# Block inverses of the delta-rule chain by one square applied three times, in place of repeated squaring

## The chip, the cores and the metric

The kernel runs as one program on the 8 NeuronCores of one Trainium2 chip (two dies of four cores). The time is that of the slowest core, in microseconds (us). The kernel before took 1099.77 us, the median of 3 runs (1098.69 to 1101.8 us). Each core has TensorE (PE, matrix products), VectorE (DVE), ScalarE (ACT), GpSimd (POOL) and a sync engine (SP) whose queue issues the loads of the weights, all in one order.

## The reference

One inference step of a one-layer decoder in float32: a prompt group (1 x 256 tokens) and a sample group (8 x 8 tokens) share the weights. Three branches (RWKV-7 time mixing, a causal spatial gate, a memory cross-attention) are merged by gates, then comes a gated MLP with a causal convolution. The change lies in the first branch, in the recurrence over tokens of each of the 16 heads (head size 64):

```python
def step(S, inp):
    r_t, w_t, k_t, v_t, av_t, bv_t = inp
    sa = jnp.einsum('bhvk,bhk->bhv', S, av_t)
    S = S * w_t[:, :, None, :] + sa[..., None] * bv_t[:, :, None, :] + v_t[..., None] * k_t[:, :, None, :]
    return S, jnp.einsum('bhvk,bhk->bhv', S, r_t)
```

Every step multiplies the state by "decay plus a rank-one term". Over a chunk of 64 tokens this is a triangular 64 x 64 system of equations, so that a chunk is computed with matrix products and the inverse of "identity minus a strictly triangular matrix".

## The kernel before

**Work per core.** Each core owns 32 prompt tokens and one row of 8 sample tokens, but runs the recurrence over all tokens up to its own: a frame of 320 columns, 5 chunks of 64. Heads go in pairs (8 pairs, `j` = 0 to 7), one head on partitions 0 to 63 and one on 64 to 127. A "chunk product" here is one 64 x 64 by 64 x 64 product for both heads of a pair; the profile shows it as 4 matrix instructions of the form 64x64 (2 heads, each in 2 instructions).

**The chain of a pair.** In a pair's chain, `A` and `B` are the two orientations of the product of the keys; masks split them into the part inside blocks of 8 tokens (`t_ad`, `t_bd`) and the part between blocks (`t_bo`). A strictly triangular 8 x 8 block has eighth power zero, so its inverse is (1 + A)(1 + A^2)(1 + A^4): `A2` and `B2` are the squares in both orientations, `B4` the fourth power, `RT1` and `RT2` multiply the running inverse `t_rt`. The same is then done over the 8 blocks of a chunk: `Q`, `QT`, then `Q2`, `QT2`, then `QT4`, applied to the columns `z` (`Z0`, `Z1`, `Z2`, `Z3`). `G` and `S0` then begin the states of the chunks, and the tail (`S1`, `S2`, `S3`, `X`, `y`, `mean`, `var`) carries them on and makes the heads' outputs; `heads_out` writes `heads_t`.

**How a step is handed on.** Each step of the chain (a "ring" step) is computed by PE into one of three PSUM banks in turn (4, 5, 6) and taken from there by DVE or ACT (`TAKEN_BY`: "d" or "a"), which form its operands. PE waits for what a step needs (`needs`), and, for the bank, until the step three places before has been taken. Tail steps and transposes ("turns") share bank 7 in the same way.

**What sets the order.** `plan()` writes one list of events, and every engine walks it in order. `SEGMENTS` gives for each pair the groups of ring steps, the tail step of the previous pair that goes with each, and a weight; `PREPARE_AFTER` gives what is prepared of the next pair behind each group (among it `z`, `za`, `ssq`, which are ring steps too), `TURN_AFTER` the transposes on DVE. Between two groups PE is given products of the weight stream (`own`, `frame`, `branch`, `query_w`, `score`) as fill, so much as the group's weight is of the sum of weights, by a small table of costs (`frame` 0.9 us a step, `own` 0.88 us, or 1.75 us in the gating value tile, which needs a second product). In pairs 0 to 6 all the fill of a pair is spent before the next pair begins; pair 7 keeps 9 us of it for its own tail.

**The queue of loads.** Weights come in units of 1 MB into 8 slots. SP's queue issues the units in order, each when PE has used up the unit that held its slot. Six more slots come into play late: the units 121, 123, 124 to 126 and 129 go into memory that the chain has left, and three of them wait until `heads_out` of the last pair (`heads_done`, line 600). All later units are queued behind that wait.

## Time and profile before

| | kernel before |
|---|---|
| median of 3 runs | 1099.77 us (1098.69 to 1101.8) |
| the profiled execution | 1097.19 us; its longest span 1095.4 us (core 3); spans of the cores 1086.0 to 1095.4 us |
| PE busy | 907.1 us (83% of the span), 7220 matrix instructions |
| DVE, ACT, POOL busy | 374.2 us (34%), 191.9 us (18%), 37.7 us (3%) |
| memory traffic | 319.17 MB, mean 291 GB/s |
| chunk products inside the chain (L708, 64x64 from and to the work area) | 2240 instructions, 85.9 us busy |

How to read it: "busy" is the time in which an instruction of the engine was under way. The page cuts the span into 40 equal slices and gives each engine's busy share of a slice in tenths. The chain of pairs 0 to 7 runs from 93 us to 564 us of the span; what follows is the rest of the merge and the MLP. An instruction's duration holds its way through the array, so that the pace of a row of matrix instructions is read from one group's start to the next group's start. In the last 530 us the loads run without a pause, at 309 to 344 GB/s in windows of 50 to 100 us.

### The profile page before, as it was taken

How to read it: one execution, taken by the hardware profiler on the slowest of the kernel's cores; microseconds unless marked ns; L12 is line 12 of the kernel's file. 1: busy time of each engine (PE TensorE's matmuls, PEld its weight loads, DVE VectorE, ACT ScalarE, POOL GpSimd, SP SyncE). 2: the span in 40 equal slices, each digit the busy share in tenths (PEclk: the TensorE clock that was granted, in tenths of full speed). 3: DMA queues.
4: the chain of work that ended last, by engine and by line, in shares of the span. 5: the costliest groups of instructions: out<-in, count | busy, mean ns of one | idle time of the engine just before them, and what ended most of it. 6: DMA issues, size and time to landing. Idle time of an engine off the chain costs nothing.

```text
span 1095.4 us, 17129 instructions; the slowest of 8 cores (1086.0 to 1095.4 us)
## 1 busy us (share of the span) xinstructions
PE 907.1 (83%) x7220; PEld 450.4 (41%) x7220; DVE 374.2 (34%) x914; ACT 191.9 (18%) x392; POOL 37.7 (3%) x76
## 2 busy tenths in 40 slices
PE   5998999899999999997999974876976766666665
PEld 2653654465657474754655421221621111111111
DVE  5264632435655474776632101011101110111012
ACT  3121312214141323232312001210000000000001
POOL 0000010000000000000000100000000000000010
PEclk9999999899999999998999998799999999999999
DMA  8969996339596979785869999999999999999996
GB/s 267 323 206 333 340 265 244 118 128 328 190 318 248 293 258 300 248 274 196 268 195 334 315 346 346 343 325 345 347 325 346 345 332 343 345 327 346 341 333 230
DMA packets 48428, 319.17 MB, mean 291 GB/s; under 512 B 6640, under 2 KB 8976, under 8 KB 11104
## 3 DMA queue, kind: packets, MB, share of 16 engines
q1 hardware_dynamic: 44448, 305.90, 82.8%
q0 software_dynamic: 3904, 12.17, 3.6%
q8 instruction: 58, 0.95, 0.4%
q14 instruction: 18, 0.15, 0.1%
HBM read 316.68 MB, written 1.37 MB: 290 GB/s over the span
## 4 chain that ended last, share of the span: by engine, by line
PE 54%; DMA 40%; DVE 3%; issue 1%; ACT 1%; SPq 0%; DVEq 0%; ACTq 0%
PE bank L692 19%; DMA weight_ring<-in_w_up 15%; PE bank L708 10%; DMA weight_ring<-in_w_down 10%; PE bank L893 8%; PE bank L899 5%; DMA rows_and_state<-in_w_out 3%; DMA ends_and_queries<-in_w_down 3%; DMA small<-in_w_up 3%; DMA small<-in_w_down 3%; DMA weight_ring<-in_w_frame 3%; PE bank L877 3%; PE bank L700 1%; PE bank L1009 1%; PE bank L987 1%; PE bank L965 1%
## 5 line engine op out<-in xcount | busy, mean ns | idle before, releaser
L692 PE MATMUL bank<-weight_ring,x_and_work 128*64 128x512 f32 x1312 | 313.0, 608 | 76.1 <-DMA weight_ring<-in_w_up 33.9
L692 PEld LDWEIGHTS bank<-weight_ring,x_and_work 128*64 128x64 f32 x1312 | 85.4, 138 | 268.4 <-issue 156.0
L893 PE MATMUL bank<-x_and_work,weight_ring 128*128 128x266 f32 x288 | 103.7, 445 | 17.0 <-DMA weight_ring<-in_w_frame 12.7
L1304 DVE TENSOR_SCALAR x_and_work<-x_and_work,consts 128x16 f32<-128x16 f32 x11 | 2.6, 236 | 326.1 <-ACT x_and_work L1093 326.1
L1090 ACT ACTIVATE x_and_work<-bank 128x256 f32<-128x256 f32 (+3 forms) x96 | 42.4, 442 | 360.5 <-PE bank L708 150.9
L708 PEld LDWEIGHTS bank<-x_and_work 64*64 64x64 f32 x2240 | 74.8, 136 | 33.5 <-issue 30.2
L708 PE MATMUL bank<-x_and_work 64*64 64x64 f32 x2240 | 85.9, 222 | 0.0
L899 PE MATMUL bank<-x_and_work,weight_ring 128*128 128x266 f32 x256 | 79.3, 392 | 0.0
L893 PEld LDWEIGHTS bank<-x_and_work,weight_ring 128*128 128x128 f32 x288 | 54.8, 207 | 33.1 <-issue 22.4
L1486 DVE STREAM_TRANSPOSE x_and_work<-x_and_work 32x160 f32<-32x160 f32 (+1 forms) x192 | 62.4, 325 | 6.6
L1300 DVE TENSOR_TENSOR x_and_work<-x_and_work 128x320 f32<-128x320 f32 (+3 forms) x98 | 51.8, 529 | 10.8 <-ACT x_and_work L1284 7.8
L899 PEld LDWEIGHTS bank<-x_and_work,weight_ring 128*128 128x128 f32 x256 | 49.6, 194 | 9.3
L708 PE MATMUL bank<-consts,x_and_work 64*64 64x64 f32 (+4 forms) x896 | 39.4, 227 | 0.0
L1093 ACT ACTIVATE x_and_work<-bank 128x512 f32<-128x512 f32 (+1 forms) x23 | 12.9, 560 | 143.1 <-PE bank L700 143.0
L1300 DVE TENSOR_TENSOR x_and_work<-bank,consts 128x320 f32<-128x320 f32 (+1 forms) x32 | 15.2, 475 | 65.9 <-PE bank L708 65.4
L667 POOL DMA_DIRECT2D out_conv_rows<-x_and_work x44 | 21.8, 502 | 427.8 <-ACT x_and_work L1090 427.6
L708 PEld LDWEIGHTS bank<-consts,x_and_work 64*64 64x64 f32 x896 | 32.4, 137 | 7.6 <-issue 7.6
L692 PE MATMUL bank<-consts,x_and_work 128*64 128x512 f32 x88 | 23.0, 643 | 11.8 <-DMA consts<-in_w_up 4.8
L877 PE MATMUL bank<-weight_ring,x_and_work 128*128 128x512 f32 x64 | 31.7, 618 | 0.0
L1300 DVE TENSOR_TENSOR x_and_work<-x_and_work,params 128x496 f32<-128x496 f32 x44 | 29.7, 675 | 1.5
L692 PE MATMUL bank<-rows_and_state,x_and_work 128*64 128x512 f32 x88 | 21.2, 603 | 10.7 <-DMA rows_and_state<-in_w_up 6.9
L692 PE MATMUL bank<-ends_and_queries,x_and_work 128*64 128x512 f32 x88 | 21.2, 602 | 9.9 <-DMA ends_and_queries<-in_w_down 6.7
(276 smaller groups left out, 829.3 us busy)
## 6 DMA issues: line engine op xcount, KB each, us to landing
weight_ring<-in_w_own SPq DMA_DIRECT2D x80, 1024.0 KB, 12.3
weight_ring<-in_w_up SPq DMA_DIRECT2D x49, 1024.0 KB, 33.6
weight_ring<-in_w_down SPq DMA_DIRECT2D x27, 1024.0 KB, 33.8
weight_ring<-in_w_branch SPq DMA_DIRECT2D x21, 1024.0 KB, 12.2
weight_ring<-in_w_frame SPq DMA_DIRECT2D x18, 1024.0 KB, 12.9
weight_ring<-in_w_query SPq DMA_DIRECT2D x8, 1024.0 KB, 8.3
weight_ring<-in_w_out SPq DMA_DIRECT2D x8, 1024.0 KB, 29.2
w_ranks<-in_w_up SPq DMA_DIRECT2D x7, 1024.0 KB, 34.3
```

Of the source, the lines that this page charges most:

```text
L667: pool.dma_start(O["conv_rows"][n, :, g, m, :], u_tok[m % 3][64 * g + s - 1:64 * g + s + 1, :])\
L692: ins = pe.matmul(out[64 * h:64 * h + 64, :], x, w[:, 512 * h:512 * h + 512], start=start, stop=stop)
L700: ins = pe.transpose(out[:, 128 * b:128 * b + 128], src[:, 128 * b:128 * b + 128], ident)
L708: ins = pe.matmul(out[r, :], a[r, :], b[r, :], start=m == 0, stop=m == len(pairs) - 1)
L877: ins = pe.matmul(bank[2 + h][:, :], x_t[:, k, A0:OFF], w[:, 512 * h:512 * h + 512], start=k == 0, stop=k == KD - 1)
L893: pe.matmul(b[0][:, 0:NF], w[:, 0:128], x_t[:, k, 0:NF], start=k == 0, stop=k == KD - 1)
L899: ins = pe.matmul(b[1][:, 0:NF], w[:, 128:256], x_t[:, k, 0:NF], start=k == 0, stop=k == KD - 1)
L965: pe.matmul(bank[r][:, 0:MEM], qk_t[:, k, r, :], mem_t[:, k, :], start=k == 0, stop=k == KD - 1)
L1090: aa.do(act.activation(dst, src, ACT.Copy, **kw), sem)
L1093: aa.turn(act.activation(dst, src, ACT.Copy, **kw), e)
L1300: vv.do(dve.tensor_tensor(o, a, b, op), sem)
L1486: vv.do(dve.transpose(c64(dst)[o, :, 32 * a:32 * a + 32], c64(src)[i, :, 32 * b:32 * b + 32]), "turned" if a and b else None)
```

## The change

The inverse inside blocks is now made with one square only, applied three times: with R0 = 1 + A, each of three steps forms R0 + A^2 (last result). That is (1 + A^2 + A^4 + A^6)(1 + A), the same inverse. `A2` and `B4` go (10 chunk products), a step `RT3` comes (5). Over the blocks likewise: `Q2` and `QT4` go (8 chunk products), `Z4` comes (4, on the columns `z`); `Z2`, `Z3` and `Z4` all use `QT2`. So 18 chunk products per pair go and nine come. `RT1`, `RT2`, `RT3` now form one chain in which each needs the one before, and so do `Z1` to `Z4`. Of the instructions that take results, ACT loses four a pair (`A2`, `B4`, `Q2`, `QT4`), DVE gains two (`RT3`, `Z4`). The groups of a pair become 11 from 10, and the sum of their weights 20.5 from 19.5.

```diff
-SEGMENTS = [(("A", "B", "beT"), "S1", 3), (("A2", "B2", "Bk"), "S2", 2), (("RT1", "B4", "Cb"), "S3", 2), ((), None, 1),
-            (("RT2", "gate", "Ck"), "X", 2), (("Q", "QT", "Z0"), "y", 2), (("Q2", "QT2", "Z1"), "mean", 2),
-            (("QT4", "Z2", "bonus"), "var", 2), (("Z3", "XB"), None, 2), (("G", "S0"), None, 1.5)]
+SEGMENTS = [(("A", "B", "beT"), "S1", 3), (("B2", "Bk"), "S2", 2), (("RT1", "Cb"), "S3", 2), (("RT2",), None, 1.5),
+            (("RT3", "gate", "Ck"), "X", 2), (("Q", "QT", "Z0"), "y", 2), (("QT2", "Z1"), "mean", 2),
+            (("Z2", "bonus"), "var", 1.5), (("Z3", "XB"), None, 1.5), (("Z4",), None, 1.5), (("G", "S0"), None, 1.5)]
...
-                 ["rest"]]
+                 ["rest"], []]
...
-                def on_z(factor, chunks):
+                def on_z(factor, chunks, of=zc):
                     for c in range(chunks):
                         z = slice(ZB[c], ZB[c] + ZW[c])
-                        ins = heads(o[:, z], [(c_(factor, c), zc[:, z])])
+                        ins = heads(o[:, z], [(c_(factor, c), of[:, z])])
                     return ins
...
-                needs = {"A2": ["B"], "B2": ["B"], "RT1": ["B2", "B"], "B4": ["A2", "B2"], "RT2": ["B4", "RT1"], "XB": ["Bk"],
-                         "Q": ["RT2", "B"], "QT": ["RT2"], "Z0": ["RT2", "beT", "Cb"], "Q2": ["QT", "Q"], "QT2": ["QT", "Q"],
-                         "Z1": ["Z0", "QT"], "QT4": ["Q2", "QT2"], "Z2": ["Z1", "QT2"], "Z3": ["Z2", "QT4"], "G": ["Z3"],
+                needs = {"B2": ["B"], "RT1": ["B2", "B"], "RT2": ["RT1"], "RT3": ["RT2"], "XB": ["Bk"],
+                         "Q": ["RT3", "B"], "QT": ["RT3"], "Z0": ["RT3", "beT", "Cb"], "QT2": ["QT", "Q"],
+                         "Z1": ["Z0", "QT"], "Z2": ["Z1", "QT2"], "Z3": ["Z2"], "Z4": ["Z3"], "G": ["Z4"],
...
-                elif name == "A2":
-                    ins = each(t_bd, t_ad)
...
                 elif name == "RT1":
-                    ins = each(t_b2, t_rt)
-                elif name == "B4":
-                    ins = each(t_a2, t_b2)
+                    ins = each(t_b2, t_a2)
...
-                elif name == "RT2":
-                    ins = each(t_bd, t_rt)
+                elif name in ("RT2", "RT3"):
+                    ins = each(t_b2, t_rt)
...
-                elif name == "Q2":
-                    ins = each(t_b2, t_a2, NC - 1)
...
-                elif name == "QT4":
-                    ins = each(t_ad, t_bd, NC - 1)
...
-                elif name == "Z3":
-                    ins = on_z(t_rt, NC - 1)
+                elif name in ("Z3", "Z4"):
+                    ins = on_z(t_bd, NC - 1, t_ad)
...
-                    tt(c64(t_rt), c64(t_ad), bmid(const("m_id"), NC), ALU.add, "rt_ready")
+                    tt(c64(t_a2), c64(t_ad), bmid(const("m_id"), NC), ALU.add, "rt_ready")
...
-                elif name in ("RT1", "RT2"):
-                    tt(t_rt, t_rt, b[:, 0:T], ALU.add, out)
+                elif name in ("RT1", "RT2", "RT3"):
+                    tt(t_rt, t_a2, b[:, 0:T], ALU.add, out)
...
-                elif name in ("Z1", "Z2", "Z3"):
+                elif name in ("Z1", "Z4"):
                     tt(zc[:, 0:ZB[4]], zc[:, 0:ZB[4]], b[:, 0:ZB[4]], ALU.add, out)
+                elif name in ("Z2", "Z3"):
+                    tt(t_ad[:, 0:ZB[4]], zc[:, 0:ZB[4]], b[:, 0:ZB[4]], ALU.add, out)
```

Three places show how the order moves. In the order below, one matrix product stands once (the profile counts it as two instructions), "x8" is eight of one form.

The first place is PE in pair 5, where `z`, `za` (written as `w_ranks` products) and `ssq` (`consts 128x266`) of pair 6 are computed. Before:

```order
L692 MATMUL bank1<-weight_ring,x_and_work 64x512 x8
L854 MATMUL bank6<-scratch,w_ranks 128x266
L854 MATMUL bank4<-scratch,w_ranks 128x266
L857 MATMUL bank5<-x_and_work,consts 128x266
L692 MATMUL bank1<-weight_ring,x_and_work 64x512 x4
L708 MATMUL bank6<-x_and_work 64x64 x10
L806 MATMUL bank4<-small,w_ranks 64x64 x2
```

After:

```order
L692 MATMUL bank1<-weight_ring,x_and_work 64x512 x8
L708 MATMUL bank6<-x_and_work 64x64 x10
L846 MATMUL bank4<-scratch,w_ranks 128x266
L846 MATMUL bank5<-scratch,w_ranks 128x266
L849 MATMUL bank6<-x_and_work,consts 128x266
L692 MATMUL bank1<-weight_ring,x_and_work 64x512 x8
L708 MATMUL bank4<-x_and_work 64x64 x10
L802 MATMUL bank5<-small,w_ranks 64x64 x2
```

`RT2` (the first `x10`) now stands directly ahead of `z`, `za`, `ssq`, and `ssq` goes into the bank of `RT2` (bank6), three places behind it, so it waits until DVE has taken `RT2`. The second `x10` is `RT3`, in the place of the old `RT2`.

The second place is DVE at the end of pair 5's chain: `consts<-consts,bank` adds a `Z` product to the columns `z`, `heads_t` is the output of the pair before, the rows behind it prepare pair 6, and `small<-bank5,consts 128x256` takes `G`. Before:

```order
L1300 TENSOR_TENSOR consts<-consts,bank6 128x291
L1496 RECIPROCAL small<-small 128x64
L1300 TENSOR_TENSOR small<-small 128x64
L1306 TENSOR_SCALAR small<-small,params 128x64
L1300 TENSOR_TENSOR small<-small 128x64
L1300 TENSOR_TENSOR heads_t<-small 128x64
L1309 SCALAR_TENSOR_TENSOR x_and_work<-x_and_work 128x320
L1300 TENSOR_TENSOR x_and_work<-x_and_work 128x320 x2
L1300 TENSOR_TENSOR small<-rows_and_state,small 128x64
L1300 TENSOR_TENSOR small<-bank5,consts 128x256
```

After:

```order
L1292 TENSOR_TENSOR x_and_work<-consts,bank5 128x291
L1490 RECIPROCAL small<-small 128x64
L1292 TENSOR_TENSOR small<-small 128x64
L1298 TENSOR_SCALAR small<-small,params 128x64
L1292 TENSOR_TENSOR small<-small 128x64
L1292 TENSOR_TENSOR heads_t<-small 128x64
L1301 SCALAR_TENSOR_TENSOR x_and_work<-x_and_work 128x320
L1292 TENSOR_TENSOR x_and_work<-x_and_work 128x320 x2
L1292 TENSOR_TENSOR small<-rows_and_state,small 128x64
L1292 TENSOR_TENSOR consts<-consts,bank4 128x291
L1301 SCALAR_TENSOR_TENSOR small<-rows_and_state,params,x_and_work 128x64
L1292 TENSOR_TENSOR small<-bank5,consts 128x256
```

The take of `Z3` is the first row in both. The take of `Z4` (`consts<-consts,bank4`) is new; eight rows that belong to the other pairs are queued between the two, and `G` on PE waits for it.

The third place is PE in pair 1, where the gating value tile ends (`bank2<-weight_ring`, `bank3<-weight_ring`) and the frame product of pair 4 begins (`bank2<-x_and_work,weight_ring`), which waits until ACT has read the banks 2 and 3. Before:

```order
L877 MATMUL bank3<-weight_ring,x_and_work 128x512
L893 MATMUL bank2<-x_and_work,weight_ring 128x266
L899 MATMUL bank3<-x_and_work,weight_ring 128x266
L708 MATMUL bank5<-x_and_work 64x64 x8
L708 MATMUL bank6<-consts,x_and_work 64x64 x6
L708 MATMUL bank6<-consts,x_and_work 64x99 x2
L714 MATMUL bank4<-small,consts 64x64 x2
L714 MATMUL bank7<-small,consts 64x64 x2
L893 MATMUL bank2<-x_and_work,weight_ring 128x266
```

After:

```order
L869 MATMUL bank3<-weight_ring,x_and_work 128x512
L708 MATMUL bank4<-consts,x_and_work 64x64 x6
L708 MATMUL bank4<-consts,x_and_work 64x99 x2
L714 MATMUL bank5<-small,consts 64x64 x2
L714 MATMUL bank7<-small,consts 64x64 x2
L885 MATMUL bank2<-x_and_work,weight_ring 128x266
L891 MATMUL bank3<-x_and_work,weight_ring 128x266
```

`Z2`, `bonus` and `var` stand now ahead of the frame product that waits, and `QT4` (the old `x8`) is gone. The order of SP's queue, with its slots and waits, is the same row for row.

## Rows read from the trace of the kernel before

**Rows 1.** The page: PE's busy tenths in 40 slices of 27.4 us.
```profile
PE   5998999899999999997999974876976766666665
```
**Rows 2.** Windows, core 3: us, busy PE, PEld, DVE, ACT, POOL, PEclk, DMA share, GB/s.
```profile
550.00:560.00 10.00, 10.00 (x109) 7.50 (x105) 1.65 (x6) 0.00 (x0) 1.04 (x2) 1.00 0.12 28
560.00:570.00 10.00, 9.50 (x55) 5.00 (x55) 5.51 (x16) 2.36 (x4) 1.25 (x2) 1.00 1.00 319
```
**Rows 3.** Waits of SP's queue: us in total, times, longest.
```profile
SPq L601 <- DVE heads_t L1300: 21.4, 1, 21.4
```
**Rows 4.** Spans and mean clocks of two cores.
```profile
core 3: 1095.4 us, clock 0.980
core 6: 1086.0 us, clock 0.986
```
**Rows 5.** Timeline, DVE, last write of `heads_t`, core 3: start us, us, what.
```profile
563.63 0.23 DVE L1300 TENSOR_TENSOR heads_t<-small 128x64 f32<-128x64 f32 x1
```
**Rows 6.** The same instruction on core 6.
```profile
558.56 0.23 DVE L1300 TENSOR_TENSOR heads_t<-small 128x64 f32<-128x64 f32 x1
```
**Rows 7.** Timeline, PE, pair 4, core 3.
```profile
362.78 1.96 PE L708 MATMUL bank<-x_and_work 64*64 64x64 f32 x60
364.58 0.28 PE L708 MATMUL bank<-x_and_work,consts 64*64 64x64 f32 x4
...
374.09 0.72 PE L854 MATMUL bank<-scratch,w_ranks 64*128 64x266 f32 x4
374.74 0.72 PE L857 MATMUL bank<-x_and_work,consts 128*128 128x266 f32 x2
...
377.25 0.80 PE L708 MATMUL bank<-x_and_work 64*64 64x64 f32 x20
377.98 0.34 PE L806 MATMUL bank<-small,w_ranks 128*64 128x64 f32 x4
...
387.84 1.15 PE L708 MATMUL bank<-x_and_work 64*64 64x64 f32 x32
...
393.33 0.68 PE L708 MATMUL bank<-x_and_work 64*64 64x64 f32 x16
...
394.70 0.71 PE L893 MATMUL bank<-x_and_work,weight_ring 128*128 128x266 f32 x2
```
**Rows 8.** Timeline, DVE, pair 4: takes of RT2 and Z3, last preparation.
```profile
378.17 0.49 DVE L1300 TENSOR_TENSOR x_and_work<-x_and_work,bank 128x320 f32<-128x320 f32 x1 [1.44 <-PE bank L708]
...
399.34 0.46 DVE L1300 TENSOR_TENSOR consts<-consts,bank 128x291 f32<-128x291 f32 x1 [0.63 <-PE bank L708]
...
403.13 0.23 DVE L1300 TENSOR_TENSOR small<-rows_and_state,small 128x64 f32<-128x64 f32 x1
```
**Rows 9.** Timeline, PE, pair 0: the frame product that waits for weights.
```profile
119.18 0.69 PE L893 MATMUL bank<-x_and_work,weight_ring 128*128 128x266 f32 x2 [0.90 <-DMA weight_ring<-in_w_frame]
```
**Rows 10.** Timeline, PE, pair 1: end of the gating value tile, next frame product.
```profile
206.91 1.98 PE L877 MATMUL bank<-weight_ring,x_and_work 128*128 128x512 f32 x4
212.50 1.22 PE L893 MATMUL bank<-x_and_work,weight_ring 128*128 128x266 f32 x2 [3.60 <-issue]
```
**Rows 11.** Windows, core 3, columns as in rows 2.
```profile
210.00:220.00 10.00, 7.50 (x56) 6.07 (x57) 2.90 (x6) 4.25 (x10) 0.00 (x0) 0.66 0.30 107
```
**Rows 12.** Timeline, PE, pair 6: the transpose that waits.
```profile
502.69 1.12 PE L700 MATMUL bank<-consts,scratch 128*128 128x128 f32 x4 [5.55 <-ACT scratch L1090]
```
**Rows 13.** Timeline, PE, pair 7: Q; then Z3, a score step, G.
```profile
534.03 1.15 PE L708 MATMUL bank<-x_and_work 64*64 64x64 f32 x32
...
544.59 0.74 PE L708 MATMUL bank<-consts,x_and_work 64*64 64x64 f32 x16
...
545.83 1.13 PE L965 MATMUL bank<-mem_region,x_and_work 128*128 128x256 f32 x4
546.89 0.68 PE L708 MATMUL bank<-consts,x_and_work 64*64 64x64 f32 x16
```
**Rows 14.** Timeline, DVE, pair 7: the take of Z2.
```profile
543.85 0.46 DVE L1300 TENSOR_TENSOR consts<-consts,bank 128x291 f32<-128x291 f32 x1
```

More of the change, by code:

```diff
@@ L759, in state @@
                     return heads(o[:, at:at + HD], terms + ([(c_(step_, n), before)] if before is not None else []))
-                needs = {"A2": ["B"], "B2": ["B"], "RT1": ["B2", "B"], "B4": ["A2", "B2"], "RT2": ["B4", "RT1"], "XB": ["Bk"],
[3 rows of a table removed]
-                         "X": ["S3"], "y": ["X", "Z3", "Ck"], "mean": ["y"], "var": ["mean"]}.get(name, [])
+                needs = {"B2": ["B"], "RT1": ["B2", "B"], "RT2": ["RT1"], "RT3": ["RT2"], "XB": ["Bk"],
[3 rows of a table added]
+                         "X": ["S3"], "y": ["X", "Z4", "Ck"], "mean": ["y"], "var": ["mean"]}.get(name, [])
                 for m in needs:
@@ L1186, in _ @@
                     else:
-                        dst, n = {"A2": (t_a2, T), "Q": (t_a2, 4 * CH), "Q2": (t_ad, 4 * CH), "B2": (t_b2, T), "B4": (t_bd, T), "XB": (t_x, T), "gate": (gate_sb[j % 2], SL),
-                                  "QT": (t_b2, 4 * CH), "QT2": (t_bd, 4 * CH), "QT4": (t_rt, 4 * CH)}[name]
+                        dst, n = {"Q": (t_a2, 4 * CH), "B2": (t_b2, T), "XB": (t_x, T), "gate": (gate_sb[j % 2], SL),
+                                  "QT": (t_b2, 4 * CH), "QT2": (t_bd, 4 * CH)}[name]
                         ring_taken(name, j, dst[:, 0:n], n)
```

8 lines of the change are left out of this document (4 added, 4 removed), and 2 rows, old and new, of the table needs.

## The prediction

> **What bounds the kernel now.** I read the page first. PE is at 9 tenths or more in nearly every slice up to the twentieth, about 550 us, and at 6 or 7 at the end [rows 1]. So there are two stretches with different limits, and the question is what lies between them. The windows around the border show it: from 550 to 560 us the memory engines are busy 0.12 of the time while PE is full, and from 560 us on they are full [rows 2]. The waits of SP's queue name what held them: one wait of 21.4 us on the write of `heads_t` [rows 3], which is the last thing the chain of pair 7 makes. On core 3 it is written at 563.63 us [rows 5] and the core ends at 1095.4 us, 531.8 us later. On core 6 it is written at 558.56 us [rows 6] and the core ends at 1086.0 us [rows 4], 527.4 us later. The loads behind that write are the same number of bytes whenever it comes, and the memory engines pause no more. So the end goes with that write, microsecond for microsecond, and the change is worth what it does to the time of pair 7's `heads_t`. Before that write PE sets the pace, except where it waits for something itself; and a wait of PE that ends on another engine's clock swallows what was saved ahead of it.
>
> **What a step costs.** Sixty instructions of the 64x64 form take from 362.78 to 364.58 us [rows 7], 0.030 us each. `A2` and `B4` are 20 instructions each, 0.60 us; `Q2` and `QT4` 16 each, 0.48 us. A pair loses 2.16 us of PE work. `RT2`, which stood alone among weight products, took 0.73 us to the next step's start [rows 7]; 20 instructions at the bare pace are 0.60. I take 0.65 us for the additional `RT` step. `Z4` has 16 instructions, 0.48 us, and splits the frame products once more, about 0.1 us; I take 0.58. That is 1.23 us new, 0.93 us less in all. All pairs at the bare pace, with nothing else, would give 9 products of 4 instructions, 8 pairs, 288 x 0.030 = 8.6 us; that is the upper bound of the gain.
>
> The Trainium skill ("TensorE: Matmul & The Clock Gate", section "Back-to-back issue gap") puts products of up to 64 columns at a floor of about 25 ns. By that the bound would be an estimated 7.2 us instead of 8.6. The row shows 30 ns, and the row decides.
>
> **The new wait for a bank.** `ssq` now stands three steps behind `RT2` and needs its bank. DVE's take of such a step begins 0.92 us behind the step's start (378.17 against 377.25) and lasts 0.49 [rows 7, 8], so the bank is free after 1.41 us. PE gets to `ssq` after 0.60 us of `RT2` and 0.65 of `z` and `za` (374.09 to 374.74) [rows 7], 1.25 us. It waits 0.16, with the hand-over about 0.2 us, in every pair but 7, which prepares nothing. The bounds are 0 and 0.5 us (a whole take). Behind `ssq` only weight products are queued, so nothing else is late, but it is PE time.
>
> **The new wait for `Z4`.** In pair 4 the take of `Z3` begins at 399.34 us and DVE is through with the outputs and the preparation behind it at 403.13 [rows 8]. If the take of `Z3` came no earlier than now, `Z4` would be taken from 403.13 to 403.6 us. PE: the group of `Q2` and `QT2` begins at 387.84 [rows 7]; without `Q2` it lasts about 1.2 us, then come 4 frame steps (0.9 each by the kernel's own cost table), the group of `Z2` 0.9, 3 frame steps, `Z3` and `XB` 1.24, 3 frame steps, `Z4` 0.58, 3 frame steps: `G` at about 387.84 + 1.2 + 3.6 + 0.9 + 2.7 + 1.24 + 2.7 + 0.58 + 2.7 = 403.5. So `G` just does not wait, with a margin near nothing. I take 0 and keep 0.5 us a pair as the other end. The takes of `RT1`, `RT2` and `Z2` have 3 us and more of other work on PE in front of what needs them in pairs 0 to 5. What ACT loses (four copies) and DVE gains (two takes of some 0.5 us) is otherwise beside PE's work and counts nothing.
>
> **The pairs one by one.**
> Pairs 2 to 5: 0.93 less, 0.2 more for `ssq`, 0.73 each, together 2.9 us.
> Pair 0: PE waits 0.90 us for weights at 119.18 [rows 9], after `RT2`; what is saved ahead of it (`A2`, `B4`) only lengthens that wait, and the `ssq` wait falls into it as well. Behind it `Q2` and `QT4` go and `Z4` comes: 0.96 less 0.58, 0.4 us.
> Pair 1: here the frame product waits 3.60 us for ACT (206.91 + 2.0 to 212.50) [rows 10]. Before, `QT4`, `Z2`, `bonus` and `var` stood behind that wait; 393.33 to 394.70 in pair 4 prices them at 1.37 us [rows 7]. Now they are gone or lie inside it, and the wait shrinks to some 2.7 us of idle time with the same end. Ahead of it 1.20 + 0.48 go and 0.65 + 0.2 come; behind it 1.37 go and 0.58 come. Together 1.6 us.
> Pair 6: a transpose waits 5.55 us [rows 12] for a copy by ACT, which stands behind a take of the tail step `var` at the end of a full DVE queue. `Q2` and `QT4` stand ahead of that point, and their 0.96 us only lengthen the wait. The point itself comes 1.20 - 0.65 - 0.2 = 0.35 us sooner, since DVE's queue starts with `Z0`. `Z4` comes behind it, 0.58. This pair is 0.2 us longer.
> Pair 7: fill is thin. `Q` (534.03) [rows 13] comes 0.55 us sooner. From there DVE's transposes set the pace: the take of `Z2` begins 9.82 us behind `Q` (543.85) [rows 14] and will again, ending at 543.76 us. Then PE must do `Z3` and `XB` (544.59 to 545.83, 1.24), a score step (1.06), `Z4` (0.55) and one more score step (1.06) [rows 13] before `G`: 547.7 us against 546.89. This pair is 0.8 us longer; the bounds are 1.2 us longer and 0.9 shorter (if nothing waits).
> Sum: -2.9 - 0.4 - 1.6 + 0.2 + 0.8 = -3.9 us. The profiled execution took 1097.19 us, so it would take 1093.3. It lies 2.6 us below the median of the runs; on the median 1099.77 the same shift gives 1095.9 us, 0.35% less.
>
> **The rivals.**
> (a) The clock stays up in pair 1. Behind the 3.60 us wait the granted clock is 0.66 on average over 210 to 220 us [rows 11], that is a good part at 1.2 GHz instead of 2.4, and the frame product lasts 1.22 us there against 0.71 [rows 7, 10]. A mean of 0.66 is 6.8 of the 10 us at the lower level; some of it lies in the idle time, the rest, 5 us or so, costs half its length. If the shorter wait leaves the clock up, about 2.6 us more are won: -6.5, 1093.3 us. For it: the wait is a quarter shorter. Against it: 2.7 us is nearer to 3.60 than to none, all eight cores would have to be spared, and the slowest one counts.
> (b) The clock falls in pair 7. `Q`'s group is followed by PE waits that grow (before the last transpose to some 0.9 us, before `Z3` to 1.2 us) with only 3 us of work between. If they bring the clock down, one stretch like that in pair 1 costs the same 2.6 us: -3.9 + 2.6 = -1.3, 1098.5 us, no change that can be told. Against it: neither wait is half as long as the one of 3.60 us.
> (c) Nothing arrives at the end, because the loads and not `heads_t` set it: 1099.8 us. Rows 2 and 3 speak against it plainly.
> (d) All waits stay as they are and the products' time is simply saved: -8.6 us, 1091.2. Pairs 0, 6 and 7 speak against it.
> (e) Slower: `Z4`'s take, queued behind the outputs and preparation on DVE, is late, and PE stands before `G` in the pairs 1 to 6. The margin is near zero [rows 8], and each microsecond DVE is late costs one in each of these pairs. It decides from 0.65 us a pair on (3.9 us over 6 pairs); with 1.5 us, 9 us are lost: +5.1, 1104.9 us. Against it: DVE idles 0.63 us just ahead of `Z3`'s take now [rows 8], and `Z3` comes earlier, not later.
>
> **How the numbers follow.** Forecast 0.48; (a) 0.17; (b) 0.15; (c) 0.04; (d) 0.05; (e) 0.11. About 0.3%, 3.3 us, is what a measurement of this kernel can tell from no change. The forecast, 3.9 us, is barely beyond it; its own range, from the bounds of `ssq` (0 to 0.5 us, 6 times), `Z4` (0 to 0.5 us, in 5 pairs) and pair 7, is 1093.5 to 1099 us, and I give it two chances in three to be seen as faster. So faster 0.32 + 0.17 + 0.05 = 0.54; within 0.3% 0.16 + 0.15 + 0.04 = 0.35; slower 0.11. The range that holds 8 in 10 runs from (d) to just past no change: 1091.2 to 1100.8 us.
>
> **What would show it.** The last write of `heads_t` on core 3 some 4 us sooner, at about 559.7 us, and the span behind it again near 532 us (if not, the first part is wrong). PE instructions 7220 less 288. A wait of about 0.2 us ahead of `ssq` and none ahead of `G` in pairs 1 to 5 (else (e)). The distance from `A` to `A` shorter by 0.7 us in pairs 2 to 5; the gap in pair 1 about 2.7 us with low clock behind it (else (a)); the wait in pair 6 about 6.5 us; a new wait of more than 1 us ahead of `Z3` in pair 7, at a clock of 1.00 (else (b)). The forecast is wrong if a new wait of half a microsecond or more stands in every pair, or if pair 7 gains time.

## The result, and the profile after

The changed kernel took 1104.66 us on the median of 8 executions, the kernel before 1100.38 us on the median of 8 beside it: ratio 1.003, 95% interval 1.0021 to 1.004. It is slower by 0.3%, 4.3 us, where 3.9 us less were forecast. (One execution of the changed kernel, 1188.55 us, was disturbed on one die and is left out of the ratio.) On two other chips the ratio was 1.0006 (0.9996 to 1.0017) and 1.0029 (1.0011 to 1.0047). Nowhere was it the forecast 0.9965.

The head of the page shows what was forecast of the work: 288 matrix instructions less, the new takes on DVE, fewer on ACT. It is core 1, span 1103.1 us; below it stands the row of the granted clock.

```profile
PE 906.4 (82%) x6932; PEld 444.7 (40%) x6932; DVE 382.0 (35%) x930; ACT 179.2 (16%) x360; POOL 37.8 (3%) x76
...
PEclk9999999999989999999899998799999999999999
```

PE does 288 instructions less and is busy as long as before (907.1 us). An instruction at half the clock is busy for longer, so the busy time hides what was saved. Four slices of the clock's row are below 9. The first is from 303 to 331 us and the second from 524 to 552 us, that is in pairs 3 and 7; the last two, from 662 us on, lie behind the pairs. The spans and clocks of the cores say more.

```profile
core 1: 1103.1 us, clock 0.978
core 2: 1088.5 us, clock 0.986
...
core 5: 1102.6 us, clock 0.975
```

Core 2 ends at 1088.5 us, core 1 at 1103.1, with the same program. In the kernel before, the cores lay between 1086.0 and 1095.4 us [rows 4]. So two cores of one kernel are the comparison to make. First the last write of `heads_t`, DVE, on core 1 and on core 2 (start us, us, engine, line, operation):

```profile
566.33 0.23 DVE L1292 TENSOR_TENSOR heads_t<-small 128x64 f32<-128x64 f32 x1
```

```profile
556.88 0.22 DVE L1292 TENSOR_TENSOR heads_t<-small 128x64 f32<-128x64 f32 x1
```

The kernel before had 563.63 and 558.56 us on its two cores [rows 5, 6]. Then windows of the 20 us in which pair 3's small products for the gating stand, core 1 and core 2, columns as in rows 2:

```profile
320.00:340.00 20.00, 19.05 (x121) 12.59 (x120) 9.93 (x27) 1.85 (x3) 0.58 (x1) 0.74 0.79 279
```

```profile
320.00:340.00 20.00, 19.06 (x173) 13.88 (x172) 13.36 (x37) 3.37 (x7) 0.59 (x1) 1.00 0.92 321
```

PE is busy 19.05 and 19.06 us, but core 1 does 121 instructions in it and core 2 173. The granted clock is 0.74 against 1.00. The timeline of PE shows the instruction at which it happens. Core 1:

```profile
320.19 0.68 PE L708 MATMUL bank<-x_and_work 64*64 64x64 f32 x16
320.71 0.69 PE L708 MATMUL bank<-consts,x_and_work 64*64 64x64 f32 x16
321.23 0.28 PE L714 MATMUL bank<-small,consts 64*64 64x64 f32 x4
322.46 0.40 PE L919 MATMUL bank<-mem_region,scratch 128*64 128x128 f32 x2 [0.95 <-DVE small L1337]
...
324.59 0.43 PE L919 MATMUL bank<-mem_region,scratch 128*64 128x128 f32 x2
324.96 0.53 PE L920 MATMUL bank<-rows_and_state,scratch 64*64 64x128 f32 x2
325.42 0.69 PE L919 MATMUL bank<-mem_region,scratch 128*64 128x128 f32 x2
...
334.06 1.09 PE L885 MATMUL bank<-x_and_work,weight_ring 128*128 128x266 f32 x2
334.94 0.84 PE L891 MATMUL bank<-x_and_work,weight_ring 128*128 128x266 f32 x2
335.62 0.61 PE L885 MATMUL bank<-x_and_work,weight_ring 128*128 128x266 f32 x2
```

The first line is `QT2`, now without `Q2` in front of it; the second is `Z1`, the third the step `mean`. Then 0.95 us of idle time for DVE, then the gating's products at 0.43 us a group, and from 325.42 us on at 0.69, the frame products behind them at 1.09 instead of 0.61. This is the level of 1.2 GHz in place of 2.4, and it lasts until 335.6 us. From `A` of pair 3 to `A` of pair 4 core 1 takes 66.83 us and core 2 62.20. All eight cores of the kernel before took 62.90 there. Five of the eight cores of the changed kernel (0, 1, 3, 5, 7) show the longer time. By the record of the granted clock the fall begins 2.25 to 2.69 us behind the gating's first product on each of them.

Cores 1 and 5 lost more in pair 7. PE of core 5 there:

```profile
529.10 0.66 PE L700 MATMUL bank<-consts,scratch 128*128 128x128 f32 x4
529.68 0.79 PE L708 MATMUL bank<-x_and_work 64*64 64x64 f32 x18
532.31 0.47 PE L708 MATMUL bank<-x_and_work 64*64 64x64 f32 x2 [1.83 <-issue]
...
534.17 2.83 PE L941 MATMUL bank<-weight_ring,ends_and_queries 128*64 128x512 f32 x6
```

In the middle of the 20 products of one step PE stands for 1.83 us, for nothing that the profile shows ("issue"), and the products behind it run at half pace. Pair 7 takes 57.8 us on this core, 55.9 on core 1, 52.6 and 52.3 on cores 3 and 6, and 50.7 on the four that do not stall; before it was 49.6 to 49.7 on all.

### The profile page after: what moved, and what is told of

Same layout as the page of the kernel before. It is cut to its first block, busy times and chain, and to the rows that moved or that the text cites. A ratio compares the mean times of both kernels' runs of the same rounds, so it can differ in the third digit from the quotient of the medians.

```text
span 1103.1 us, 16505 instructions; the slowest of 8 cores (1088.1 to 1103.1 us)
## 1 busy us (share of the span) xinstructions
PE 906.4 (82%) x6932; PEld 444.7 (40%) x6932; DVE 382.0 (35%) x930; ACT 179.2 (16%) x360; POOL 37.8 (3%) x76
## 3 DMA queue, kind: packets, MB, share of 16 engines
HBM read 316.68 MB, written 1.37 MB: 288 GB/s over the span
## 4 chain that ended last, share of the span: by engine, by line
PE 53%; DMA 39%; DVE 4%; issue 1%; ACT 1%; SPq 0%; DVEq 0%; ACTq 0%
PE bank L692 19%; DMA weight_ring<-in_w_up 15%; PE bank L708 10%; DMA weight_ring<-in_w_down 10%; PE bank L885 8%; PE bank L891 5%; DMA small<-in_w_up 3%; DMA rows_and_state<-in_w_out 3%; DMA ends_and_queries<-in_w_down 3%; DMA small<-in_w_down 3%; PE bank L869 3%; DMA weight_ring<-in_w_own 2%; PE bank L700 1%; PE bank L1001 1%; PE bank L979 1%
## 5 line engine op out<-in xcount | busy, mean ns | idle before, releaser
L708 PEld LDWEIGHTS bank<-x_and_work 64*64 64x64 f32 x2080 | 72.2, 137 | 44.5 <-issue 40.7
L708 PE MATMUL bank<-x_and_work 64*64 64x64 f32 (+1 forms) x2080 | 85.7, 225 | 2.8 <-issue 1.8
L1082 ACT ACTIVATE x_and_work<-bank 128x256 f32<-128x256 f32 (+3 forms) x64 | 29.3, 458 | 288.4 <-PE bank L692 149.8
L708 PE MATMUL bank<-consts,x_and_work 64*64 64x64 f32 (+4 forms) x768 | 33.5, 226 | 1.2 <-DVE consts L1292 1.0
L708 PEld LDWEIGHTS bank<-consts,x_and_work 64*64 64x64 f32 x768 | 27.8, 137 | 8.3 <-issue 5.4
L1292 DVE TENSOR_TENSOR x_and_work<-x_and_work,bank 128x320 f32<-128x320 f32 x24 | 11.7, 487 | 53.0 <-PE bank L708 52.8
```

What stands on the lines that cost most here:

```text
L708: ins = pe.matmul(out[r, :], a[r, :], b[r, :], start=m == 0, stop=m == len(pairs) - 1)
L1082: aa.do(act.activation(dst, src, ACT.Copy, **kw), sem)
L1292: vv.do(dve.tensor_tensor(o, a, b, op), sem)
```

## The experiments

The theory after the comparison: (1) the saved products are saved as forecast, but pair 3's order lets the granted clock fall, 4.6 us on the cores where it happens, and the slowest core counts. Rivals: (2) the fall belongs to a place in time, not to the work; (3) the additional groups cost what the products save, in every pair; (4) the added groups and waits of pair 7 cause the stalls there. Two questions came up on the way: does the end still go with `heads_t`, and what are the stalls in pair 7? "Pair" below is the distance from one pair's `A` to the next one's; a core counts as fallen where pair 3 is 4 us or more over the others of its kernel.

### The gating behind the fill, and QT2 twice

```diff
-             (3, 1): [...], (3, 2): [...], (3, 6): [("gating",)], (3, 8): [("b_turn",)]}
-    after = {(3, 0): [("gv_root",)], (6, 0): [("mem_root",)]}
+             (3, 1): [...], (3, 2): [...], (3, 8): [("b_turn",)]}
+    after = {(3, 0): [("gv_root",)], (3, 6): [("gating",)], (6, 0): [("mem_root",)]}
```

> The changed kernel, with pair 3's gating event (the small products of L919 and L920 that wait for VectorE) moved in the order from ahead of the fill under pair 3's step mean to behind the frame work of that fill, so that frame products fill the wait and stand between the thin groups. Theory 1 (the products' time is saved as forecast; the thin group QT2, the wait of 0.95 us behind it and the 64-row products let the granted clock fall in pair 3 on most cores, which costs 4.6 us there): no core falls below 1.00 between 320 and 340 us, pair 3 is 62.2 us or less on all eight cores, and only pair 7's stalls on two of the cores remain: 1100 to 1101 us, ratio to before about 1.000. Theory 2 (the fall goes by where in time the kernel is, not by the work there): the fall stays between 320 and 340 us on five of eight cores, at whatever products stand there: 1104 to 1105 us. Theory 3 (each pair's added group costs more than the products removed): pair 3's length changes by under 0.5 us and the time stays at 1104.5 us.

Measured: ratio 0.9994 (0.9985 to 1.0004). Pair 3 took 62.5 us on all eight cores. PE of core 1, where the frame products now stand between the thin group and the gating:

```profile
321.95 0.28 PE L724 MATMUL bank<-small,consts 64*64 64x64 f32 x4
322.16 0.71 PE L909 MATMUL bank<-x_and_work,weight_ring 128*128 128x266 f32 x2
...
325.94 0.43 PE L943 MATMUL bank<-mem_region,scratch 128*64 128x128 f32 x2
...
331.00 0.43 PE L943 MATMUL bank<-mem_region,scratch 128*64 128x128 f32 x2
```

The wait of 0.95 us is gone, and all of the gating's products run at 0.43. The same products at nearly the same time keep the clock, so (2) as it was put is refuted. The time did not follow all the way: against the changed kernel on the same chip (1.0006, below) it is 0.12% less, and the two intervals overlap. Pair 7 stalled on cores 0, 3 and 6 (53.5 to 55.0 us).

```diff
+                elif name == "QT2" and j == 3:
+                    each(t_a2, t_b2, NC - 1)
+                    ins = each(t_a2, t_b2, NC - 1)
```

> The changed kernel, with pair 3's QT2 products issued twice over into the same columns (16 products more, in that pair alone; the result is the same). They stand where Q2's products stood before the change, ahead of pair 3's gating. Their own price at full clock is 0.48 us. Theory 1: with the group as dense as it was, the granted clock stays at 1.00 between 320 and 340 us on all or nearly all cores and pair 3 takes 62.7 us where the changed kernel has 66.8: 0.48 us of work added makes the kernel about 4 us faster, 1100 to 1101 us. Theory 2 and theory 3: pair 3 takes 0.5 us more than in the changed kernel, 1105 us.

Measured: ratio 0.9988 (0.9978 to 0.9998), but pair 3 was 67.15 us on three cores and 62.58 on five. The products given back did not protect it. That the thinner group alone is the cause was my reading, and it is not borne out.

### The two kernels again

> The changed kernel once more, in the same rounds as the others. Theory 1: the fall between 320 and 340 us is a property of the kernel and is there again on about half of the cores or more, pair 3 66.8 us there and 62.2 us elsewhere; ratio to before 1.002 to 1.004. A theory that the falls in pair 3 and the stalls in pair 7 were one execution's accident: no such falls in this profile and a ratio still at 1.003, so that the loss would be elsewhere.

> The kernel before once more, for a second profile of its clocks. Theory 1: granted clock 1.00 between 320 and 340 us on all eight cores, falls only near 210 and 500 us, pair 3 62.9 us and pair 7 49.6 us on all. If the falls belonged to the execution and not to the kernel, some core would show one in pair 3 here.

Measured: 1.0006 (0.9996 to 1.0017) for the changed kernel. Five cores fell in pair 3 (66.7 to 66.8 us against 62.20), 0, 1, 2, 4 and 7 this time; the fall comes 2.08 to 2.71 us behind the gating's first product. The kernel before: 62.9 us on all eight, pair 7 49.55 to 49.70 on all. What differs from the first profile is the time behind `heads_t`, 536.4 us on the mean of its cores, where the first profile had 530.5 and the fourteen others, whatever kernel, 533.6 to 538.0. The profile on which the sum was made was a quick execution in its second half. This bears on the first comparison too. The mean of the eight spans was 5.1 us longer in the changed kernel's first profile than in that of before, and 3.1 of them lie behind `heads_t` (533.6 us against 530.5); only 2.1 us had come by then.

### Thinning the kernel before

```diff
                 elif name == "Q2":
-                    ins = each(t_b2, t_a2, NC - 1)
+                    ins = each(t_b2, t_a2, 1 if j == 3 else NC - 1)
```

> The kernel before, with one edit: in pair 3 Q2's group issues the products of one chunk in place of four (12 matmuls less in the whole program; three chunks of Q2 are left out of what is computed). Everything else, the waits too, stands as in the kernel before. This is the thinning ahead of gating by itself. Theory 1 (the thin stretch around gating lets the granted clock fall): the clock is below 1.00 between 320 and 340 us on some of the cores, where the kernel before shows 1.00 on all eight of both profiles, and pair 3 takes about 67 us there instead of 62.9. Rival (only the whole of the change, with its 0.95 us wait and its other groups, does it): pair 3 takes 62.5 us on all eight cores and the time is that of before within 0.1%.

Measured: 62.55 us in pair 3 on all eight cores, no fall. (The kernel leaves three of `Q2`'s four chunks uncomputed.) I took this for the rival's proof, that 12 products less ahead of the gating do not bring the clock down. It is weaker than that, as the table under "Is it pair 3?" shows: none of these eight cores met the moment at which the changed kernel falls. The time was 1.0011 of before (1.0002 to 1.0021); in the profile three cores stalled in pair 7, which the kernel before does not do in either profile.

### Does the end go with heads_t?

```diff
                 elif name == "A2":
-                    ins = each(t_bd, t_ad)
+                    for _ in range(3 if j in (4, 5) else 1):
+                        ins = each(t_bd, t_ad)
```

and the same for `B4`, `Q2` and `QT4`.

> The kernel before, with the products of A2, B4, Q2 and QT4 issued three times over into the same columns in pairs 4 and 5 (same result), which adds 2 x 2.16 us of TensorE in each of these pairs, 8.6 us before the last heads_t. Behind 580 us the DMA share is 1.00 up to 1040 us on every core. Theory 5a (the stream of weights behind the pairs starts when they end, and its rate sets the rest, so what a pair saves or costs comes out whole at the end): the last heads_t is 8.6 us later and the mean span 7.7 to 8.6 us longer, about 1112 us. Theory 5b (the stream has its own start, so that pairs lie beside it): the last heads_t is 8.6 us later and the spans grow by under 4 us, 1104 to 1108 us. The prediction took the first without the DMA row.

Measured: ratio 1.009 (1.007 to 1.011), 1114.07 against 1104.66 us. Pairs 4 and 5 took 58.3 to 59.0 us where they took 54.1, 8.7 us more in the two on the mean of the cores; the last `heads_t` came at 570.9 us on the mean of the cores, 7.5 us later than in the second profile of before, and over all executions the mean span of the cores grew by 9.3 us. Theory 5a holds: what is added in a pair arrives at the end. (The prediction had said so from rows 2 and 3; the remark in the expectation that it lacked the DMA row is wrong.) The windows behind the pairs, core 3, say why; the last two columns are the DMA share and GB/s:

```profile
640.00:760.00 120.00, 81.36 (x348) 24.86 (x342) 15.04 (x34) 14.03 (x34) 3.99 (x8) 0.91 1.00 340
760.00:900.00 140.00, 99.16 (x454) 36.74 (x452) 14.66 (x27) 6.35 (x13) 7.91 (x16) 0.99 1.00 338
900.00:1040.00 140.00, 91.74 (x370) 24.75 (x368) 19.54 (x36) 6.42 (x12) 7.52 (x16) 0.96 1.00 338
```

The memory engines are full at 338 to 340 GB/s, PE is not. The stream cannot catch up.

### The halves of the change

> Only the half of the change within blocks: A2 and B4 gone and RT2, RT3 by one square in all pairs, the half over the blocks (Q2, QT4, Z3) as before. Sizes read in pair 4 of the changed kernel: -0.58 and -0.59 for the products, +0.73 for the added group, so -0.4 us a pair. Theory 1: Q2's group stands ahead of gating as before, so that the clock stays at 1.00 between 320 and 340 us on all cores, pair 3 is 62.6 us, and the time is 0.1 to 0.3% under before. Rival (the half within blocks is what lets the clock fall): pair 3 is about 67 us on some cores and the time is not under before's.

The edit here and in the kernels below is two sets of pairs; a pair outside a set has that half as before:

```diff
+RT_NEW, Z_NEW = (0, 1, 2, 3, 4, 5, 6, 7), ()
...
+         (("QT2", "Z1") if zn else ("Q2", "QT2", "Z1"), "mean", 2),
```

Measured: ratio 0.9977 (0.9966 to 0.9988). No fall in pair 3 (62.2 us on all eight), pair 4 53.72 us, pair 7 49.6 on seven cores; core 1 stalled there for 3.80 us. The half within blocks is faster than before by itself.

> Only the half of the change over the blocks: Q2 and QT4 gone, Z3 and Z4 by one square, in all pairs, the half within blocks (A2, B4, two steps of RT) as before. In the changed kernel a clean pair 4 took 53.66 us and with the inner half alone 53.72, so this half should be worth under 0.1 us a pair: pair 4 about 54.0 us. Theory 1 in its present form (this half, and not the inner one, brings the falls): the granted clock falls behind gating between 320 and 340 us on about half of the cores, pair 3 there 4.3 to 4.6 us longer, pair 7 50.7 us instead of 49.6 on the undisturbed cores, and the time is that of before or up to 0.3% above. Rival (the falls need both halves): no fall in pair 3, and the time within 0.1% of before.

(`RT_NEW` holds no pair, `Z_NEW` all.) Measured: ratio 1.0012 (0.9998 to 1.0026). Three cores fell in pair 3 (67.1 to 67.2 us against 62.6 to 63.1), pair 4 took 54.01 us, pair 7 50.1. The half over the blocks saves 0.07 us in pair 4, and with it the fall is there.

### Is it pair 3?

> The kernel before in every pair but pair 3, which has both halves of the change. If the fall is made by what stands in pair 3: about half of the cores show it there (66 to 67 us instead of 62.2). If it is made by what came earlier (the pairs ahead run in another order of fills): pair 3 takes 62.2 us on all eight cores. Otherwise the times are those of before, pair 7 49.6 us.

(Both sets hold pair 3 alone.) Measured: ratio 1.0045 (1.0028 to 1.0062). Seven of eight cores fell (67.1 us). PE of core 4, where one pair of eight is changed:

```profile
329.00 0.40 PE L943 MATMUL bank<-mem_region,scratch 128*64 128x128 f32 x2 [0.94 <-DVE small L1361]
...
331.14 0.51 PE L943 MATMUL bank<-mem_region,scratch 128*64 128x128 f32 x2
331.58 0.69 PE L944 MATMUL bank<-rows_and_state,scratch 64*64 64x128 f32 x2
```

> The changed kernel in every pair but pair 3, which is that of before. If the fall is made by what stands in pair 3: 62.9 us there on all eight cores, and the time is about that of the changed kernel with gating moved, 0.9995 of before. If it is made by what came earlier: 67 us on about half of the cores.

(Both sets hold all pairs but 3.) Measured: ratio 0.9979 (0.9967 to 0.999). Seven cores 62.5 us; one fell. With one pair of eight put back the changed kernel is faster than before by 0.2%, and 0.5% faster than with it (1.0029 on the same chip). Not all of the 0.5%, 5.5 us, is the fall: no core of this profile stalled in pair 7, and five did in that of the changed kernel. Pair 3's own order changes how many cores fall there, but the old one is no full protection, as the one core shows.

Counted over all profiles: with the half over the blocks in pair 3 and the gating ahead of its fill, 27 of 48 cores fell (the changed kernel 14 of 24, `outer_only` 3, `pair3_new` 7, `qt2_twice` 3 of 8 each); with that half as before in pair 3 (`q2_one_chunk` counted with these), 1 of 64; with it, and the gating behind the fill, 0 of 16.

These counts read as if the old order kept the clock up. The traces say more. The falls of the granted clock in the pairs of one core begin on a regular beat, with the same step on all 128 profiled cores, to 0.01 us. Only where the beat lies differs. Carried on from a core's falls in other pairs, it gives the first beat behind the gating's first product also on the cores that did not fall there. Where it lies 2.08 to 2.71 us behind that product, and the gating stands ahead of its fill, every core fell; where it lies elsewhere, one did (at 1.94 us, in `pair3_new`):

| kernels | cores with the beat at 2.08 to 2.71 us | of these fallen | other cores | of these fallen |
|---|---|---|---|---|
| changed kernel, three profiles | 14 | 14 | 10 | 0 |
| `outer_only`, `pair3_new`, `qt2_twice` | 12 | 12 | 12 | 1 |
| half over the blocks as before in pair 3, eight profiles | 1 | 1 | 63 | 0 |
| gating behind its fill, two profiles | 7 | 0 | 9 | 0 |

Given the beat, which cores fall is not chance; where the beat lies differs from execution to execution. And the old order was hardly tested: the one core of it that met the moment fell. `pair3_new` shows how the change meets it. Ahead of pair 3 it is the kernel before, but its gating begins 38.32 us behind `A` in place of 39.06. That is 0.74 us sooner, and it moves the beat from 1.1 to 1.6 us, where 11 of 16 cores of the kernel before have it, to 1.9 to 2.4, where seven of eight cores have it and fell. Moving the gating behind its fill does protect: seven cores met the same moment and kept the clock. A kernel that varies only the time at which the gating starts was not run.

> The changed kernel a third time, to see how its ratio to before differs from chip to chip (1.003 and 1.0006 so far), with a profile of the clock in pair 3 and of the rate at which the weights stream behind 580 us. If the first ratio was made by a rate that was 0.7% lower in its execution than in the profile of before (339.5 and 337.2 GB/s on the mean of the cores), the ratio here is nearer to 1.0006; if the kernel itself sets that rate, it is near 1.003. Pair 3 66.8 us on about half of the cores in either case.

Measured: 1.0029 (1.0011 to 1.0047), four cores fallen in pair 3, five stalled in pair 7. The time behind `heads_t` was 537.6 us, in the range of the other kernels (no profile of before was taken on this chip), so a slow stream is not needed for such a ratio. The spans of each core in every execution show another part. Beside it on that chip, the mean of the eight spans was 1099.3 us for before and 1100.0 for the changed kernel, only 0.8 us more; the slowest core was 1103.1 and 1106.3, 3.2 us more. About half the cores lose 4.6 us, and the time is that of the slowest. The same comparison beside `after_again` gives 0.4 us less on the mean and 0.9 us more on the slowest.

### Versions without the loss

(Both sets hold pairs 0 to 5, and the gating stands behind its fill as in `gating_later`.)

> The changed kernel in pairs 0 to 5, with pair 3's gating behind the frame work of its fill, and pairs 6 and 7 with their products as before. Theory 1 and 4 (the losses are the clock's fall in pair 3 and the added groups with their stalls in pair 7): pair 3 62.5 us and pair 7 49.6 us on all eight cores, last heads_t 3 to 4 us earlier on the mean of the cores than in the kernel before, 0.3% faster than before (ratio 0.997). Theory 3 (the added groups cost as much as the products removed): no change against before within 0.1%. If pair 7's falls come from the end of pair 6 and not from the added groups, pair 7 stays at 52 us or more on some of the cores.

Measured: ratio 0.9983 (0.9972 to 0.9994). Pair 3 62.5 us on all eight cores, the last `heads_t` at 560.0 us on the mean, 3.4 us earlier than in the second profile of before and 1.4 earlier than in the first. But pair 7 took 49.55 us on one core only and 50.3 to 53.1 on seven, which stalled for 0.5 to 2.5 us. The stalls are not made by the added groups of pair 7, and theory 4 as it was put falls.

> The half within blocks in all pairs, the half over the blocks in pairs 0 and 1 alone, where the changed kernel was 1 to 2 us shorter than the kernel before (pair 1 88.2 to 91.2 us, before 91.2 to 92.6); pairs 2 to 7 have Q2, QT4 and Z3 as before. Theory 1: no fall in pair 3 (62.2 us on all cores), pair 7 49.6 us apart from cores with a stall of issue, the last heads_t 3 to 4 us ahead of before on the mean of the cores: ratio 0.9965 to 0.997. Rival (what pair 1 saves is lost again in a wait behind it): the ratio of the inner half alone, 0.9977.

(`RT_NEW` holds all pairs, `Z_NEW` pairs 0 and 1.) Measured: ratio 0.9974 (0.9962 to 0.9987), the best of all, though it cannot be told from the next. No fall in pair 3, but all eight cores stalled in pair 7, 1.1 to 3.6 us, between 534 and 539 us. PE of core 6:

```profile
535.22 0.48 PE L981 MATMUL bank<-mem_region,x_and_work 128*128 128x256 f32 x1
539.29 0.92 PE L981 MATMUL bank<-mem_region,x_and_work 128*128 128x256 f32 x3 [3.59 <-issue]
```

> The half within blocks alone once more, beside the one above on the same chip. Theory 1: pair 3 62.2 us on all eight cores, pair 4 53.7 us, ratio 0.9977 within 0.001. If the earlier ratio was made by that chip, it is above 0.999.

Measured: ratio 0.9979 (0.9968 to 0.999), pair 3 62.2 us on all eight cores, on another chip. Core 1 alone stalled again, and at the same place of pair 7 (28.4 us behind its `A` both times). PE of core 1, then the instruction queue (packets, MB, share of 16 engines) from 535 to 536 us:

```profile
534.01 0.85 PE L718 MATMUL bank<-x_and_work 64*64 64x64 f32 x21
538.38 0.90 PE L718 MATMUL bank<-x_and_work 64*64 64x64 f32 x11 [3.52 <-issue]
```

```profile
q8 instruction: 1, 0.02, 7.5%
```

One packet of 0.02 MB of this queue lands inside the stall; on core 5 of the changed kernel one lies between 529 and 530 us, ahead of the end of its stall at 532.31, and on core 6 above one between 536 and 537. On core 2 of `inner_again`, which doesn't stall, it comes between 531 and 532, ahead of need. So I read the stalls as PE's instructions arriving late. All traces together say the same: the 16 profiles have 53 such stalls of 0.3 us or more in pair 7, and every one ends 2.2 to 3.0 us behind the start of a packet of this queue, while two packets of it stand 8.5 us apart on the median there. `wide_pairs`, with more instructions in pairs 4 and 5, stalls in pair 6 too, on six cores. Nothing was varied to test the reading, and why a packet comes late stays open. The Trainium skill ("Runtime: NRT & Kernel Launch", section "Instruction fetch mechanics") says that instructions are fetched in blocks by a DMA queue of their own and that the cost is mostly hidden. The packets have 16 KB each in these traces. That the cost is hidden agrees with the kernel before, which has no such stall, and not with `outer_in_first_two`, if the reading is right.

## Why the prediction was wrong, point by point

**What the end goes by: right.** The step "the end goes with that write, microsecond for microsecond" [rows 2, 3] holds: 8.7 us more in pairs 4 and 5 made 9.3 us more on the mean core. Only the 532 us behind it was one quick execution's.

**The pairs without the clock: about three quarters of the sum, the terms off.** Cores 2 and 4 have no fall in pair 3 and no stall. From pair 1's `A` to the last `heads_t` they took 421.1 and 421.0 us before and 418.4 after on both, 2.7 and 2.6 us less; the forecast for these pairs was 3.5. Pair 0 differs by more from core to core (46.0 to 48.6 us) than the 0.4 us forecast for it. The groups of pair 4 on core 2 after the change, PE:

```profile
365.10 0.80 PE L708 MATMUL bank<-x_and_work 64*64 64x64 f32 x20
365.83 0.72 PE L846 MATMUL bank<-scratch,w_ranks 64*128 64x266 f32 x4
366.56 0.72 PE L849 MATMUL bank<-x_and_work,consts 128*128 128x266 f32 x2
367.20 3.65 PE L692 MATMUL bank<-weight_ring,x_and_work 128*64 128x512 f32 x16
...
381.37 0.68 PE L708 MATMUL bank<-x_and_work 64*64 64x64 f32 x16
381.88 0.69 PE L708 MATMUL bank<-consts,x_and_work 64*64 64x64 f32 x16
...
394.32 0.74 PE L708 MATMUL bank<-x_and_work 64*64 64x64 f32 x16
394.99 0.72 PE L885 MATMUL bank<-x_and_work,weight_ring 128*128 128x266 f32 x2
```

| term, pair 4 | forecast | measured |
|---|---|---|
| `A2`, `B4` go | -1.20 | -0.58, -0.59 |
| `Q2`, `QT4` go | -0.96 | -0.46, -0.47 |
| one `RT` step more (365.10 to 365.83) | +0.65 | +0.73 |
| `ssq` waits for its bank (`z` to the weight products, 1.37 us where it was 1.30) | +0.20 | +0.07 |
| `Z4` (394.32 to 394.99) and the frame products cut once more | +0.58 | +0.67, +0.21 |
| pair 4 | -0.73 | -0.42 |

The products removed were priced rightly, at 0.029 us each. The added groups were priced too low: 20 products alone among other work take 0.73 us for 0.58, 16 take 0.67 for 0.46, and the frame products that are cut once more another 0.21. That is why the half over the blocks, 0.93 us of products against 0.88 us of `Z4`, was worth nothing even without the clock.

Pair by pair, on cores without a fall or stall: pair 2 -0.12 and pairs 4 and 5 -0.42 each, for -0.73 forecast. In pair 2 a wait of PE for DVE (L906, 17 us behind `A`) is 0.94 us long where it was 0.62. Pair 3 -0.70 is as forecast by luck: a wait for DVE early in it shrank from 1.39 to 1.04 us. Pair 1: -1.4 to -2.7 us where the clock falls behind its wait, for -1.6, and 3.1 and 4.0 us less on cores 1 and 3, where it stays up. That is rival (a); it is worth 1.7 us more than on the other cores (88.16 us against 89.84), where 2.6 was said. Its wait is 2.70 us, as forecast. Core 2 here, core 1 below:

```profile
208.74 1.22 PE L885 MATMUL bank<-x_and_work,weight_ring 128*128 128x266 f32 x2 [2.70 <-issue]
```

```profile
210.01 0.69 PE L885 MATMUL bank<-x_and_work,weight_ring 128*128 128x266 f32 x2 [2.71 <-issue]
```

Pair 6: -0.5 to -1.1 us on five cores and +0.2 to +0.6 on three, for +0.2. Its wait, which was to grow to 6.5 us, is 5.4 at the longest: the copy that it waits for came sooner too. A new wait of 1.04 us stands there, `Z2` for the take of `Z1`, which the prediction did not have. Pair 7: +1.0 us for +0.8. The waits are where they were put, but smaller. Core 2:

```profile
532.38 0.63 PE L700 MATMUL bank<-consts,scratch 128*128 128x128 f32 x4 [0.83 <-DVE small L1337]
...
536.11 1.32 PE L708 MATMUL bank<-x_and_work 64*64 64x64 f32 x36 [0.95 <-DVE x_and_work L1292]
```

The wait ahead of `Z3` is 0.95 us where more than 1 was said. `G` waits for `Z4` nowhere in pairs 1 to 5, and in pair 6 for under 0.2 us on some cores: rival (e), the slower side of the forecast, is refuted, and the slowdown came from elsewhere. That its 1104.9 us lie beside the measured 1104.66 is coincidence. (The bounds that the prediction names for its own terms add up to 1093.0 to 1100.6 us, wider than the 1093.5 to 1099 it gives; the measured time is outside both.)

**The clock: this is the step that failed.** The prediction weighed the granted clock in pair 1 (a) and pair 7 (b), the places where PE's waits grow, and took it as unchanged everywhere else. It never looked at pair 3, where the gating's products, small ones with a wait of 0.9 us ahead of them, follow a group that the change thins. There over half of the cores (14 of 24 in three profiles) lost 4.6 us, more than the whole forecast gain. Rival (b) had the mechanism, in the wrong pair and at 2.6 us instead of 4.6. The second missing step is what turns half into all: the time is that of the slowest of eight cores, so a fall on any late core takes the gain from the kernel. By these figures a core with the fall is 4.6 - 2.6 = 2 us later than before; the rest of the 4.3 us would be the stalls of pair 7 and the time behind `heads_t`, and no run parts the two. For pair 7 the forecast looked for waits on DVE and found them; what cost more there, up to 1.8 us and the clock behind it (7.1 us in all on core 5), was a stall that the profile of before does not show on any core.

**What stays open.** How much of the fall is the new order in pair 3 and how much only the moment. Which cores fall goes with the beat (the table), and the change moved the gating against it; whether the thinner group makes it worse is not shown, since the old order met the critical moment on one core only and `q2_one_chunk` on none. `QT2` twice does not undo the fall (three of three that met the moment). Open too are how much of the ratio is the fall (taking it away gave 0.12% on one chip and, with the stalls gone as well, 0.5% on another) and what brings the stalls in pair 7. That they come late in the instruction stream was not tried by a kernel.

## What to carry to other kernels

Before pricing a saving in matrix work, list every stretch of small products with a wait beside it, at today's granted clock, and ask what the clock would cost there: a fall of one stretch (4.6 us here) outweighs eight pairs of 0.4 us. On eight cores compare the cores of one execution first; a change that sends half of them down a slower way is nearly as slow as if it sent all. A stretch that never fell on 16 cores may only have missed the moment; a change anywhere ahead of it can move it there. Splitting a change into its halves paid: the half within blocks gave 0.2% (0.9977 and 0.9979 on two chips), the other nothing (1.0012).

## What the runs showed of the hardware

The granted clock can fall or stay with the same instructions in the same order: 14 of 24 cores of the changed kernel fell in pair 3, each time from 2.08 to 2.71 us behind the gating's first product, and 10, whose beat lay elsewhere, did not. With the gating behind 3.8 us of frame products it stayed up there on all 16 cores tried. PE stood for up to 3.8 us with nothing to wait for in pair 7, on no core of three kernels (`before` in two profiles, `outer_only`, `pair3_old`) and on all eight of another (`outer_in_first_two`); each of the 53 stalls ended 2.2 to 3.0 us behind a packet of the instruction queue.
